# Seven products in place of eight for the gate and up projections, with the weights' sums formed in DRAM

## The chip, the cores and the metric

The kernel runs on one core of a Trainium2 chip. The metric is the device time of one execution in microseconds (us); the table below gives the three runs. A profiled execution of the same kernel, recorded by the hardware, supplies every row shown here.

## The reference, cut to what matters

The kernel computes one step of a one-layer hybrid encoder: an input projection, three mixers (window attention, gated delta rule, stick-breaking attention), an output projection, and a feed-forward network (FFN) with a causal depthwise convolution of three taps. The change concerns the last part:

```
h = x * (1 + scale_f(c)) + shift_f(c)
g = causal_dwconv3(h @ w_gate)                  # w_gate, w_up: 1024 x 2816
f = (silu(g) * (h @ w_up)) @ w_down             # w_down: 2816 x 1024
x = layer_norm2(alpha * x + gate_f(c) * f)
```

There are 2048 prompt tokens and 128 sample tokens (8 sequences of 16, each with its own convolution history), so 2176 tokens or 17 tiles of 128. All values are fp32. The last two rows of `h @ w_gate` of each sequence are outputs as well.

## The kernel before, in words

**Stages.** The program is a sequence of stages, each with its own buffers and one hand-written instruction list per engine; the engines meet at a barrier between stages. In order: front (input norm, modulation, input projection), window (L1480), delta (L2443), stick (L1873), mix-out (`stage_mix_out`, L808), FFN (`stage_ffn`, L1058). Order within a stage is that of the written lists; engines wait for one another on counting semaphores.

**How an fp32 product is formed.** Both operands are split into a rounded part (`high`, ScalarE) and the rest (`low`, VectorE: operand minus high). TensorE then runs three matmuls per block of 128: high x high, high x low, low x high (L1258, L1259, L1260 for gate and up; L1271 for down).

**Mix-out** forms x1 = LN1(...) and h tile by tile (17 tiles), writes x1 and h transposed to DRAM (`S["x1"]`, `S["h2T"]`, the latter stored by ScalarE's queue at L993). ScalarE rounds each tile of h (L991), GpSimd forms its low part (`low_of_h`, L897) and SP stores that to `S["h2T_low"]` (`store_low`, L866). GpSimd also computes the norm's reciprocal root. VectorE ends a tile's norm with TENSOR_SCALAR at L1028.

**FFN.** Tokens come in five groups of 3, 4, 4, 3 and 3 tiles (`TILES_OF`). For each group, 22 blocks of 128 channels follow one another. A block has, for gate and then up, 8 blocks of the inner dimension x 3 parts = 24 matmuls into one PSUM bank each. Per block SP loads 512 KB of w_gate and of w_up (`load_gu`), ScalarE rounds each (L1293), VectorE forms the low parts (L1355), ScalarE copies gate out of PSUM (L1314) and applies silu (L1319), VectorE does the three taps (L1402, then L1405 twice) and multiplies by up straight from PSUM (L1432) into `hidden`, which stays in SBUF. Then come 2 x 22 down steps (two halves of 512 output columns): SP loads 256 KB of w_down into a ring of four, ScalarE rounds it and the block of hidden (L1299 and below), VectorE forms the low parts (L1361, L1365), TensorE multiplies 3 parts for each tile of the group. The down results use four banks of their own (`ps_D`) and, in the second half, two of gate and up's. VectorE takes them out (L1453, L1456); the second norm of a group is spread over the next group's blocks, and for the last group it follows at the end. GpSimd loads h, its low part and x1 for each group, computes reciprocal roots and stores y.

The order of a unit of TensorE's work, and what it waits for:

```
pe.wait_ge(s["hidden_ready" if j else "raw_ready"], it * FC + (c + 1))   # bank free
pe.wait_ge(s[f"low_ready{j}"], it * FC + (c + 1))                        # weights split
for k in range(DC):
    pe.matmul(out, w_high, h_high, start=(k == 0), stop=False)
    pe.matmul(out, w_high, h_low, start=False, stop=False)
    last = pe.matmul(out, w_low, h_high, start=False, stop=(k == DC - 1))
```

**GpSimd around the window and delta stages.** At the end of GpSimd's list of the window stage, `build_delta_masks` builds the delta stage's masks. GpSimd's list of the delta stage (L2602 on) begins with three loads of small rows to all partitions (`a_log`, `dt_bias`, `norm_w`) on GpSimd's DMA queue, and waits for them; then each of 16 tiles and the samples has about ten GpSimd operations. SP loads the delta stage's tiles four ahead.

## Time and profile before

| | |
|---|---|
| runs | 3513.94, 3520.44, 3523.04 us, median 3520.44 |
| the profiled execution's own time | 3517.25 us |
| its span in the profile | 3515.6 us, mean granted TensorE clock 0.969 |
| TensorE busy | 3307.5 us (94%) |
| VectorE busy | 2050.3 us (58%) |
| ScalarE busy | 1436.4 us (41%) |
| GpSimd busy | 423.6 us (12%) |
| DMA | 138 GB/s over the span |
| window stage | from 717 to 843 us of the span |
| delta stage | 843 to 1352 |
| stick stage | 1352 to 1683 |
| mix-out | 1683 to 1913 |
| FFN | 1913 to 3515.6 |

The profile's page gives the busy time of each engine and its share of the span, the span in 40 slices, the chain of work that ended last, and the costliest groups of instructions. Matmuls overlap in the array, so a busy TensorE is not yet TensorE at its peak: the distance between two starts is the price of one, and its recorded duration is longer. Besides the page, the trace was asked for windows (busy time per engine in a stretch), groups by form, single instructions in order of time, and DMA issues. The program names in rows are those of the buffers (`h2T_group_high` is `hT_high` of the FFN).

### The profile page before, as it was taken

The numbers are of one execution on the slowest core, as the hardware profiler recorded it, in microseconds if no ns is written. First come the engines' busy times: TensorE is split into PE (matmuls) and PEld (weight loads), VectorE is DVE, ScalarE is ACT, GpSimd is POOL, SyncE is SP. The second block draws the span as 40 slices with busy tenths as digits, with TensorE's granted clock in tenths as the row PEclk, the third lists the DMA queues.
The fourth block names the chain that finished last, engine by engine and source line by source line (L and its number), as shares of the span: only waits on it lengthen the run. The fifth ranks groups of instructions, "written<-read, shape, count | busy, mean of one in ns | idle before, by whom it ended". The sixth has DMA issues, their size and how long they took to land. (4 is left out here: it accounts for less than half of the span.)

```text
span 3515.6 us, 63903 instructions
## 1 busy us (share of the span) xinstructions
PE 3307.5 (94%) x25781; PEld 2848.2 (81%) x25781; DVE 2050.3 (58%) x3393; ACT 1436.4 (41%) x2774; POOL 423.6 (12%) x653
## 2 busy tenths in 40 slices
PE   5999999976899998999896999999999999999997
PEld 3999999944888886666785997888888889988995
DVE  3555556654445445666786655555555556656755
ACT  2434444443344445666342334223432343343333
POOL 1000000021456552000133000000000000000000
PEclk8999999987899999999997999999999999999999
DMA  7577766742021114333466545344334433544532
GB/s 264 169 218 233 219 177 184 202 137 67 11 78 39 37 30 169 133 126 123 160 219 203 175 132 162 102 138 139 98 99 124 125 120 117 180 147 123 162 100 94
DMA packets 637954, 486.54 MB, mean 138 GB/s; under 512 B 63288, under 2 KB 581671, under 8 KB 637611
## 3 DMA queue, kind: packets, MB, share of 16 engines
q1 hardware_dynamic: 593080, 396.74, 37.7%
q0 software_dynamic: 23376, 65.93, 5.3%
q10 hardware_dynamic: 21216, 19.93, 1.8%
q8 instruction: 200, 3.28, 0.4%
q14 instruction: 82, 0.67, 0.1%
HBM read 397.51 MB, written 86.05 MB: 138 GB/s over the span
## 5 line engine op out<-in xcount | busy, mean ns | idle before, releaser
L1258 PE MATMUL ps_gate_up<-h2T_group_high,w_gate_up_high 128*128 128x384 f32 (+1 forms) x1760 | 627.9, 357 | 2.3 <-DVE w_gate_up_low L1355 2.3
L1259 PE MATMUL ps_gate_up<-h2T_group_low,w_gate_up_high 128*128 128x384 f32 (+1 forms) x1760 | 627.6, 357 | 0.0
L1260 PE MATMUL ps_gate_up<-h2T_group_high,w_gate_up_low 128*128 128x384 f32 (+1 forms) x1760 | 627.5, 357 | 0.0
L1258 PEld LDWEIGHTS ps_gate_up<-h2T_group_high,w_gate_up_high 128*128 128x128 f32 x1760 | 331.2, 188 | 29.9 <-issue 2.4
L1259 PEld LDWEIGHTS ps_gate_up<-h2T_group_low,w_gate_up_high 128*128 128x128 f32 x1760 | 331.2, 188 | 27.6
L1260 PEld LDWEIGHTS ps_gate_up<-h2T_group_high,w_gate_up_low 128*128 128x128 f32 x1760 | 331.2, 188 | 27.4
L1293 ACT ACTIVATE w_gate_up_high<-w_gate_up 128x1024 fp32r<-128x1024 f32 x220 | 233.1, 1059 | 176.8 <-PE ps_gate_up L1260 151.4
L1355 DVE TENSOR_TENSOR w_gate_up_low<-w_gate_up,w_gate_up_high 128x1024 fp32r<-128x1024 f32 x220 | 268.9, 1222 | 50.5 <-ACT w_gate_up_high L1293 50.4
L1361 DVE TENSOR_TENSOR w_down_low<-w_down_ring,w_down_high 128x512 fp32r<-128x512 f32 x220 | 152.2, 692 | 234.3 <-ACT w_down_high L1299 234.1
L458 PE MATMUL ps_feature<-hT_high,w_in_high 128*128 128x384 f32 (+1 forms) x816 | 271.8, 333 | 9.6 <-DVE hT_low L632 8.4
L460 PE MATMUL ps_feature<-hT_high,w_in_low 128*128 128x384 f32 (+1 forms) x816 | 266.7, 327 | 0.0
L459 PE MATMUL ps_feature<-hT_low,w_in_high 128*128 128x384 f32 (+1 forms) x816 | 266.7, 327 | 0.0
L1299 ACT ACTIVATE w_down_high<-w_down_ring 128x512 fp32r<-128x512 f32 x220 | 138.9, 632 | 286.0 <-PE ps_down L1271 215.1
L606 DVE TENSOR_TENSOR w_in_low<-w_in_ring,w_in_high 128x1024 fp32r<-128x1024 f32 (+1 forms) x150 | 170.0, 1140 | 125.0 <-ACT w_in_high L522 125.0
L1271 PE MATMUL ps_down<-w_down_high,hidden_high 128*128 128x512 f32 x528 | 212.9, 403 | 5.2 <-DVE gated_down L1453 3.5
L1271 PE MATMUL ps_down<-w_down_high,hidden_low 128*128 128x512 f32 x528 | 206.7, 391 | 0.0
L1271 PE MATMUL ps_down<-w_down_low,hidden_high 128*128 128x512 f32 x528 | 206.4, 391 | 0.0
L522 ACT ACTIVATE w_in_high<-w_in_ring 128x1024 fp32r<-128x1024 f32 (+1 forms) x150 | 148.4, 990 | 130.6 <-PE ps_token L478 89.0
L1314 ACT ACTIVATE gate_raw<-ps_gate_up 128x384 f32<-128x384 f32 (+2 forms) x110 | 56.4, 513 | 330.4 <-PE ps_gate_up L1260 330.4
L1402 DVE TENSOR_SCALAR gated_down<-gate_raw,ffn_taps 128x384 f32<-128x384 f32 (+2 forms) x110 | 47.6, 433 | 203.0 <-ACT gate_raw L1314 202.6
L458 PEld LDWEIGHTS ps_feature<-hT_high,w_in_high 128*128 128x128 f32 x816 | 154.5, 189 | 14.1 <-issue 12.4
L459 PEld LDWEIGHTS ps_feature<-hT_low,w_in_high 128*128 128x128 f32 x816 | 154.6, 189 | 0.0
(460 smaller groups left out, 6694.6 us busy)
## 6 DMA issues: line engine op xcount, KB each, us to landing
w_gate_up<-in_w_gate SPq DMA_DIRECT2D x110, 512.0 KB, 3.6
w_gate_up<-in_w_up SPq DMA_DIRECT2D x110, 512.0 KB, 3.7
w_down_ring<-in_w_down SPq DMA_DIRECT2D x220, 256.0 KB, 2.6
w_in_ring<-in_w_in SPq DMA_DIRECT2D x84, 512.0 KB, 4.3
w_ada_ring<-in_w_ada SPq DMA_DIRECT2D x48, 512.0 KB, 5.8
early_w_chunk<-in_cache_c_k SPq DMA_DIRECT2D x32, 512.0 KB, 6.5
early_w_chunk<-in_cache_c_v SPq DMA_DIRECT2D x32, 512.0 KB, 4.8
d_convT<-scratch_convT SPq DMA_DIRECT2D x17, 576.0 KB, 4.1
```

The costliest lines, as they stand in the source:

```text
L458: pe.matmul(out, high[:, cols], h_high, start=(k == 0), stop=False)
L459: pe.matmul(out, high[:, cols], h_low, start=False, stop=False)
L460: last = pe.matmul(out, low[:, cols], h_high, start=False, stop=(k == DC - 1))
L522: act.activation(w_high[:, u % SPLIT, 0:width], w[:, u % RAW, 0:width], ACT.Identity).then_inc(s["high_ready"], 1)
L606: dve.tensor_tensor(w_low[:, u % SPLIT, 0:width], w[:, u % RAW, 0:width], w_high[:, u % SPLIT, 0:width].bitcast(F32), ALU.subtract).then_i ...
L1258: pe.matmul(out, w_high, h_high, start=(k == 0), stop=False)
L1259: pe.matmul(out, w_high, h_low, start=False, stop=False)
L1260: last = pe.matmul(out, w_low, h_high, start=False, stop=(k == DC - 1))
L1271: last = pe.matmul(down_bank(half, t, tiles), h[:, j % WR, tok], w[:, j % WR], start=(c == 0 and part == 0), stop=(c == FC - 1 and part == 2))
L1293: act.activation(flat(wgu_high[:, c % 2, j]), flat(wgu[:, c % 2, j]), ACT.Identity).then_inc(s[f"high_ready{j}"], 1)
L1355: dve.tensor_tensor(flat(wgu_low[:, c % 2, j]), flat(wgu[:, c % 2, j]), flat(wgu_high[:, c % 2, j]).bitcast(F32), ALU.subtract).then_inc(s ...
L1361: dve.tensor_tensor(wd_low[:, j % WR], wd[:, j % WD], wd_high[:, j % WR].bitcast(F32), ALU.subtract).then_inc(s["wd_split"], 1)
```

## The change

**The FFN becomes two stages**, `stage_ffn_up` (all of gate, up, convolution and product) and `stage_ffn_down`, with a barrier between; `hidden` goes through DRAM (`S["hidden"]`, 22 x 128 x 2176).

**Gate and up by Strassen's seven products.** The inner dimension is halved (4 blocks of 128 each), the channels are halved (block c and block c + 11 form a pair), and the tokens come in three pieces, each of two halves of 368, 360 or 360 tokens. A unit is gate or up of one pair in one piece; units alternate gate, up, and a piece has 22 of them. A unit has seven products M5, M2, M3, M4, M1, M6, M7 of 4 blocks x 3 parts = 84 matmuls in five banks (M6 accumulates onto M3's bank, M7 onto M4's). The operands of the products are quarters of h and of the weights, or sums and differences of two quarters.

- Of the weights, the sums of the upper and lower inner halves and those of the two channel halves are formed once in DRAM (`S["w_row_sums"]`, `S["w_col_sums"]`): four DMAs from DRAM to DRAM (`copy_first_part`) stand at the end of GpSimd's window list, four accumulating DMAs (`add_second_part`, the addend read from DRAM) in GpSimd's delta list at steps 2, 5, 8 and 11. SP loads per unit two blocks of row sums, two quarters of weights and one block of column sums, 1.5 MB together. One difference of two quarters is formed by VectorE (L1384).
- Of h, GpSimd forms five sums and differences for each piece (L1169, L1174, L1179). ScalarE rounds and VectorE takes the rest of seven operands. h is therefore no longer split in mix-out: `low_of_h`, `store_low` and the rounding at L991 go, with `S["h2T_low"]`.
- Results: ScalarE copies M5 and M2 out of PSUM, VectorE forms six sums per unit with one PSUM operand each (L1397). `first_early`, `second_early` and so on name them.
- ScalarE does the convolution's first tap, VectorE the two others for two blocks (L1446, four instructions per pair), ScalarE silu, and GpSimd the product of the two branches over 2 x 736 elements (L1215). GpSimd also keeps the convolution's history.
- In the last piece `sample_rows` and the samples' taps come on top.

**Down** (`stage_ffn_down`) takes groups of 4, 4, 4, 3 and 2 tiles, loads 256 KB of w_down and the block of hidden for each of the 2 x 22 steps into rings of eight, splits four ahead, and uses four banks for each half. The norm of a group is spread over the next group's steps, the outputs of the convolution rows are turned at the start.

**Smaller things**: three unused masks among the constants go; the selection constants live in the front stage only.

The diff, cut to its core:

```diff
-            def low_of_h(n, slot, uses):
-                pool.wait_ge(s["high_ready"], n + 1)
-                pool.wait_ge(low_stored[slot], uses * 16 + 16)
...
-                act.activation(flat(hT_high, slot), flat(hT, slot), ACT.Identity).then_inc(s["high_ready"], 1)
...
-def stage_ffn(nc, K, IN, OUT, S):
+def stage_ffn_up(nc, K, IN, S, w_sums, last_raw):
+    PIECES = ((0, 368), (736, 360), (1456, 360))
...
+            sp.wait_ge(w_sums["added"], 64)
...
+            def gate_hidden(g):
+                n = PIECES[g // PAIRS][1]
+                pool.wait_ge(s["silu_done"], 2 * g + 2)
+                pool.wait_ge(s["added"], 6 * (2 * g + 1) + 6)
+                pool.tensor_tensor(up[:, :, 0:2 * n], up[:, :, 0:2 * n], conv[:, :, 0:2 * n], ALU.mult
+                                   ).then_inc(s["hidden_ready"], 1)
...
+                for i in range(PRODUCTS):
+                    pe.wait_ge(s["low_ready"], 4 * u + LOW_OF[i])
+                    if u % PER == 0:
+                        pe.wait_ge(s["x_low_ready"], PRODUCTS * p + i + 1)
...
+                    if i == M6:
+                        pe.wait_ge(s["added"], 6 * u + 1)
+                    if i == M7:
+                        pe.wait_ge(s["added"], 6 * u + 2)
+                    out = ps[:, BANK_OF[i], 0:n]
+                    for k in range(HALF_K):
...
+            for u in range(UNITS):
+                g, p, ahead, ends = pair_of(u), piece_of(u), u + 1 < UNITS, ends_piece(u)
+                if u:
+                    first_early(u - 1)
+                low(u, 4)
+                if is_up(u):
+                    convolve(g)
+                first_late(u)
...
+                if ahead:
+                    low(u + 1, 1)
+                    difference(u + 1)
+                second_early(u)
...
+def stage_ffn_down(nc, K, IN, OUT, S, last_raw):
+    TILES_OF = (4, 4, 4, 3, 2)
+    RING, SPLIT = 8, 4
...
+def copy_first_part(pool, n, w_sums, IN, S):
+    total, first, _ = weight_sum(n, IN, S)
+    pool.dma_start(total, first).then_inc(w_sums[f"copied{n}"], 16)
...
+def add_second_part(pool, n, w_sums, IN, S):
+    total, _, second = weight_sum(n, IN, S)
+    pool.wait_ge(w_sums[f"copied{n}"], 16)
+    pool.dma_start(total, second, accum_op=ALU.add, max_dma_last_dim=4 * D_FF // 2).then_inc(w_sums["added"], 16)
...
             build_delta_masks(pool, M)
+            for n in range(4):
+                copy_first_part(pool, n, w_sums, IN, S)
...
+                if k in (2, 5, 8, 11):
+                    add_second_part(pool, (k - 2) // 3, w_sums, IN, S)
```

Three places show what the change does to the order. The first is VectorE's list of before in the FFN, one channel block of 384 tokens (`gated_down` serves as the convolution's buffer, `gate_raw` is gate's result, `w_gate_up_low` the weights' low parts):

```order
L1402 TENSOR_SCALAR gated_down<-gate_raw,ffn_taps 128x384
L1405 SCALAR_TENSOR_TENSOR gated_down<-gate_raw,ffn_taps,gated_down 128x384 x2
L1427 COPY ffn_hist<-gate_raw 128x2
L1355 TENSOR_TENSOR w_gate_up_low<-w_gate_up,w_gate_up_high 128x1024
L1432 TENSOR_TENSOR hidden<-gated_down,ps_gate_up 128x384
L1355 TENSOR_TENSOR w_gate_up_low<-w_gate_up,w_gate_up_high 128x1024
```

The second is VectorE's list after the change, one up unit of the first piece (`up_post` holds gate's results, the convolution and up's results; `const_gates` holds M5, M2 and two partial sums; `ps_products` is PSUM). The rows are `first_early` of the gate unit, the split of the M6 and M7 weights, the taps, `first_late`, the next unit's first split and difference, `second_early`, `diagonal_part`, the second split, and `second_late` with the third split behind it:

```order
L1397 TENSOR_TENSOR up_post<-ps_products,const_gates 128x368
L1377 TENSOR_TENSOR up_w_low<-up_w_raw,up_w_high 128x1024
L1446 SCALAR_TENSOR_TENSOR up_post<-up_post,ffn_taps 128x736 x4
L1397 TENSOR_TENSOR up_post<-const_gates,ps_products 128x368
L1377 TENSOR_TENSOR up_w_low<-up_w_raw,up_w_high 128x1024
L1384 TENSOR_TENSOR up_w_diff<-up_w_raw 128x512
L1397 TENSOR_TENSOR up_post<-const_gates,ps_products 128x368
L1397 TENSOR_TENSOR const_gates<-ps_products,const_gates 128x368
L1377 TENSOR_TENSOR up_w_low<-up_w_raw,up_w_high 128x1024
L1397 TENSOR_TENSOR const_gates<-ps_products,const_gates 128x368
L1397 TENSOR_TENSOR up_post<-const_gates,ps_products 128x368
L1377 TENSOR_TENSOR up_w_low<-up_w_diff,up_w_high 128x512
```

Six sums of 368 out of PSUM take the place of the one product of 384 per block, and a unit's splits are three of 1024 and one of 512 for two blocks of channels. TensorE's seventh product waits for `second_early`, which stands behind the taps.

The third is GpSimd's list from the window stage into the delta stage after the change (`delta_run_sum` is the last of the masks):

```order
L2694 AFFINE_SELECT delta_run_sum<-delta_run_sum 128x128
L1724 DMA scratch_w_row_sums<-in_w_gate 128x11264
L1724 DMA scratch_w_col_sums<-in_w_gate 1024x1408
L1724 DMA scratch_w_row_sums<-in_w_up 128x11264
L1724 DMA scratch_w_col_sums<-in_w_up 1024x1408
L1744 UNCONDITIONAL_BRANCH
L1744 ISA x5
L2856 UNCONDITIONAL_BRANCH
L2859 DMA d_a_log<-in_b_a_log 128x6
L2859 DMA d_dt_bias<-in_b_dt_bias 128x6
L2859 DMA d_norm_w<-in_b_norm_w 128x64
```

The four copies now stand on GpSimd's queue between the masks and the delta stage's three small rows; before, nothing stood there.

## Rows read from the trace of the kernel before

**Rows 1.** Windows: from:to, length; PE, PEld, DVE, ACT, POOL busy; clock; DMA; GB/s.
```profile
1683.00:1913.00 230.00, 205.18 (x952) 169.90 (x952) 186.14 (x177) 88.34 (x170) 63.02 (x69) 0.94 0.61 193
1924.20:3491.20 1567.00, 1561.82 (x7524) 1361.43 (x7524) 913.45 (x1563) 583.14 (x902) 19.94 (x27) 1.00 0.43 132
3491.20:3515.60 24.40, 2.58 (x23) 1.94 (x22) 14.47 (x20) 2.56 (x2) 2.75 (x5) 0.68 0.22 73
```

**Rows 2.** Matmuls in order of time: start, us, what; 256, 384 and 512 columns.
```profile
639.77 0.28 PE L460 MATMUL ps_feature<-hT_high,w_in_low 128*128 128x256 f32 x1
...
640.85 0.28 PE L460 MATMUL ps_feature<-hT_high,w_in_low 128*128 128x256 f32 x1
...
1949.01 0.33 PE L1260 MATMUL ps_gate_up<-h2T_group_high,w_gate_up_low 128*128 128x384 f32 x1
...
1953.16 0.33 PE L1260 MATMUL ps_gate_up<-h2T_group_high,w_gate_up_low 128*128 128x384 f32 x1
...
2229.82 0.39 PE L1258 MATMUL ps_gate_up<-h2T_group_high,w_gate_up_high 128*128 128x512 f32 x1
...
2242.52 0.39 PE L1260 MATMUL ps_gate_up<-h2T_group_high,w_gate_up_low 128*128 128x512 f32 x1
```

**Rows 3.** The chain of waits: one stretch of the down projection, four tiles.
```profile
2446.23 59.85 PE ps_down L1271 x264
```

**Rows 4.** Groups of instructions by form: count, busy, mean ns, idle before.
```profile
L1355 DVE TENSOR_TENSOR w_gate_up_low<-w_gate_up,w_gate_up_high 128x1024 fp32r<-128x1024 f32 x220 | 268.9, 1222 | 50.5 <-ACT w_gate_up_high L1293 50.4
...
L1293 ACT ACTIVATE w_gate_up_high<-w_gate_up 128x1024 fp32r<-128x1024 f32 x220 | 233.1, 1059 | 176.8 <-PE ps_gate_up L1260 151.4 <-DMA w_gate_up<-in_w_gate 15.0 <-DMA w_gate_up<-in_w_up 10.3
...
L1405 DVE SCALAR_TENSOR_TENSOR gated_down<-gate_raw,ffn_taps,gated_down 128x512 f32<-128x512 f32 x88 | 66.2, 752 | 6.6
...
L1432 DVE TENSOR_TENSOR hidden<-gated_down,ps_gate_up 128x384 f32<-128x384 f32 x66 | 36.5, 552 | 31.2 <-PE ps_gate_up L1260 31.2
...
L897 POOL TENSOR_TENSOR h2T_tile_low<-h2T_tile,h2T_tile_high 128x1024 f32<-128x1024 f32 x17 | 40.4, 2378 | 5.8 <-ACT h2T_tile_high L991 5.8
...
L1259 PEld LDWEIGHTS ps_gate_up<-h2T_group_low,w_gate_up_high 128*128 128x128 f32 x1760 | 331.2, 188 | 27.6
```

**Rows 5.** VectorE, then GpSimd, in order of time, in the delta stage.
```profile
1003.37 0.15 DVE L3188 TENSOR_TENSOR d_factor_logs<-d_sums,d_norm_logs 128x6 f32<-128x6 f32 x1
1003.44 0.97 DVE L3189 TENSOR_TENSOR d_minus_gc<-d_norm_logs,d_sums 128x6 f32<-128x6 f32 x1
...
1002.42 3.90 POOL L2641 TENSOR_TENSOR d_minus_L<-d_matrices,delta_level_T 128x384 f32<-128x384 f32 x4
```

**Rows 6.** Timeline and one row of windows, last mixed tile to first gate matmul.
```profile
1893.55 2.82 DVE L1028 TENSOR_SCALAR x_tile<-x_tile,ln_mean_var,ln_rstd 128x1024 f32<-128x1024 f32 x1 [1.08 <-POOL ln_rstd L129]
...
1905.66 2.33 POOL L897 TENSOR_TENSOR h2T_tile_low<-h2T_tile,h2T_tile_high 128x1024 f32<-128x1024 f32 x1 [5.81 <-ACT h2T_tile_high L991]
...
1913.00 0.39 SPq L1151 DMA_DIRECT2D w_gate_up<-in_w_gate  x1
...
1913.00:1924.20 11.20, 2.52 (x44) 2.44 (x45) 1.94 (x4) 1.06 (x1) 6.92 (x12) 0.50 1.07 267
```

**Rows 7.** Timeline of GpSimd from masks to delta; two rows of windows.
```profile
758.62 0.29 POOL L2438 TENSOR_SCALAR_AFFINE_SELECT delta_run_sum<-delta_run_sum 128x128 f32<-128x128 f32 x1
...
843.87 0.61 POOL L2603 DMA_DIRECT2D d_a_log<-in_b_a_log  x1 [84.95 <-POOLq L1490]
...
849.44 0.20 POOL L2622 TENSOR_TENSOR d_soft_in<-d_zero,d_zba 128x6 f32<-128x6 f32 x1 [3.39 <-DMA d_norm_w<-in_b_norm_w]
...
720.00:740.00 20.00, 9.43 (x92) 6.70 (x93) 9.33 (x24) 5.93 (x26) 9.64 (x30) 0.54 1.07 316
780.00:800.00 20.00, 20.00 (x220) 13.56 (x214) 15.60 (x35) 13.76 (x57) 0.00 (x0) 1.00 0.11 41
```

**Rows 8.** DMA issues: size of one, median us to landing.
```profile
w_down_ring<-in_w_down SPq DMA_DIRECT2D x220, 256.0 KB, 2.6
...
scratch_h2T<-h2T_tile ACTq DMA_DIRECT2D x17, 512.0 KB, 4.4
```

More of the change, by code:

```diff
@@ L1123, in stage_ffn @@
+        loaded = [signal(nc, ctx, "down", f"loaded{b}") for b in range(RING)]
+        x_loaded = [signal(nc, ctx, "down", f"x_loaded{b}") for b in range(2)]
         block = ctx.enter_context(nc.Block())
@@ L1168, in _ @@
-            sp.wait_ge(s["rows_stored"], 64)
+            for n in range(FGROUPS * STEPS):
+                it, j = n // STEPS, n % STEPS
+                half, c, r = j // FC, j % FC, n % RING
+                if n >= RING:
+                    sp.wait_ge(s["wd_split"], n - RING + 1)
+                    sp.wait_ge(s["hidden_split"], n - RING + 1)
+                sp.dma_start(wd[:, r], IN["w_down"][0, c * P:(c + 1) * P, half * 512:half * 512 + 512]).then_inc(loaded[r], 16)
+                sp.dma_start(hid[:, r, 0:TILES_OF[it] * P], S["hidden"][c, :, BEFORE[it] * P:BEFORE[it + 1] * P]
+                             ).then_inc(loaded[r], 16)
@@ new lines, in _ @@
+            turn_last(range(0, 16))
+            for n in range(FGROUPS * STEPS):
+                if n == 4:
+                    pe.wait_ge(s["last_copied"], 1)
+                    turn_last(range(16, FC))
+                it, j = n // STEPS, n % STEPS
+                half, c, tiles = j // FC, j % FC, TILES_OF[it]
+                pe.wait_ge(s["wd_split"], n + 1)
+                pe.wait_ge(s["hidden_split"], n + 1)
+                if c == 0 and it:
+                    pe.wait_ge(s["down_copied"], 2 * BEFORE[it - 1] + (half + 1) * TILES_OF[it - 1])
+                if c == 0 and half == 1 and it == 0:
+                    pe.wait_ge(s["last_copied"], 2)
+                for t in range(tiles):
+                    tok = slice(t * P, (t + 1) * P)
+                    for part, (h, w) in enumerate(((act_high, wd_high), (act_high, wd_low), (act_low, wd_high))):
+                        last = pe.matmul(ps_D[:, half, t], h[:, n % SPLIT, tok], w[:, n % SPLIT],
+                                         start=(c == 0 and part == 0), stop=(c == FC - 1 and part == 2))
+                    if c == FC - 1 and t < tiles - 1:
+                        last.then_inc(s["down_done"], 1)
+                last.then_inc(s["step_done"], 1)
@@ L1339, in _ @@
+            for n in range(FGROUPS * STEPS):
+                round_step(n)
+                if n in (1, 6):
+                    part = int(n == 6)
+                    c0, c1 = (0, 16 * P) if part == 0 else (16 * P, D_FF)
+                    act.wait_ge(s["last_ps"], part + 1)
+                    act.activation(out_rows[:, c0:c1], ps_D[0:NL, 1].rearrange("p a b -> p (a b)")[:, 0:c1 - c0], ACT.Identity
+                                   ).then_inc(s["last_copied"], 1)
         @block.vector
```

905 lines of the change are left out of this document (528 added, 377 removed).

## The prediction, made before the changed kernel ran

> **What bounds the kernel now.** I read the busy times by stretch first, then the matmuls one by one, then the groups of instructions by form, and last the places the change touches. In the feed-forward stage TensorE is busy 1561.8 of 1567.0 us at full clock, VectorE 913 and GpSimd 20 [rows 1]: the stage is bound by TensorE. A matmul's duration is latency; its price is the distance between starts [rows 2]: 256 columns 1.08/9 = 0.120 us, 384 columns 4.15/24 = 0.173, 512 columns 12.70/56 = 0.227. That is a line of about 0.042 us per 100 columns with a small fixed part, so fewer columns are worth nearly their share. The down projection runs at the same 0.227 (264 matmuls in 59.85 us) though TensorE tests two semaphores every 12 matmuls [rows 3]: satisfied waits are free.
>
> The code has 1056 gate/up matmuls in each of three groups of 384 tokens and two of 512, and 2244 down matmuls: 3168 x 0.173 + 2112 x 0.227 + 2244 x 0.227 = 548 + 479 + 509 = 1536 us. The stretch is 1567 long [rows 1], so 31 us are waits and slow clock.
>
> **The change part by part.** All against the profiled execution (span 3515.6, run 3517.3); the median of the runs is 3520.4, so I add 4.8 at the end.
>
> *Matmuls.* One unit is 7 products x 4 blocks x 3 parts = 84 matmuls over two channel blocks and two token halves; 22 units per piece, 1848 matmuls, in pieces of 368, 360 and 360 columns. On the line above these take 0.166 and 0.163 us: 1848 x 0.166 + 3696 x 0.163 = 909 us in place of 1027. **-118.** Down stays at 509.
>
> *Do the other engines keep up?* A unit lasts 84 x 0.163 = 13.7 us on TensorE. VectorE, scaled by width from [rows 4], needs in a gate unit 3 x 1.22 + 2 x 0.61 (splits and difference) + 6 x 0.52 (sums out of PSUM) = 8.0 us; in an up unit also four convolution steps of 720, 4 x 1.06: 12.2 us. ScalarE needs 3.5 x 1.06 + 2 x 0.5 + up to 3.2 = 8.0 at most. GpSimd's product over 1440 elements is 2.38 x 1440/1024 = 3.3 us for each pair of units. I followed one up unit: `second_early`, on which the seventh product waits, comes about 10.5 us after the unit starts, and the seventh product is due at 11.8. So no wait in most units, with 1.3 us to spare. Bounds: 0 if ever later work fits too, 40 if each of 33 up units is 1.2 late. I take **+5**, for the last piece, whose convolutions have six more instructions, and the units in which GpSimd forms the next sums.
>
> *GpSimd against VectorE.* In the delta stage a VectorE instruction of 6 elements that reads two SBUF operands takes 0.15 us when GpSimd is at an instruction's boundary and 0.97 when it begins just after one; it then ends with GpSimd's [rows 5]. I price such pairs as one after the other. The 3.3 us product falls at the start of a gate unit, which has 5.7 us of slack, so it is hidden; if that slack went, it would cost 33 x 3.3 = 109. The Trainium skill (SBUF — State Buffer, Who interferes with whom) says that a VectorE instruction with two SBUF inputs contends with a GpSimd instruction that reads SBUF, the shared ports being an exclusive lock. It speaks against moving the product to GpSimd; the trace agrees (0.97 against 0.15). By the rule alone the sum would be no other; taken as free sharing, the start below would be 9 us shorter.
>
> *Start of the stage.* Mix-out loses GpSimd's low part: in the last tile TENSOR_SCALAR (2.82) overlaps it and the low part (2.33) stands in front of the last store [rows 6]. The h2T store now ends the stage (4.4 to land [rows 8]): **-4**. The tiles before are bound by TensorE: nothing. Then 1.6 MB of weights and 3.0 MB of x must land before the first product, where before a first matmul came 11.2 us after the first load; at the 267 GB/s of that stretch [rows 6] 17 us, with latency 19. GpSimd's five sums of 1472 (3.4 each) and VectorE's seven rests (1.76 each) and three other splits (2.4) exclude one another: 17 + 15 = 32, then a last product, about 35 until unit 0 ends, of which 14 are its own. 19 + 35 - 14 = 40 against 11.2: **+29** (bounds +18, all overlapped, to +40).
>
> *Two piece boundaries.* VectorE has 7 x 1.72 = 12.0 more, and GpSimd's diagonal 3.3 shuts it out: 15.3 against the slack of an up and a gate unit (1.5 + 5.7): 8 us each, **+17** (0 to 30).
>
> *Up to down.* After the last product: VectorE 0.5, GpSimd 3.3, a store of 0.7 MB about 4, the barrier 2 (as between mix-out and here), the first ring pair 3 to 4 (2.6 for w_down alone [rows 8]), splits 2, and some us at the lower clock (the granted clock was 0.50, its level of 1.2 GHz, over the 11.2 us of such a gap [rows 6]). **+18** (12 to 25).
>
> *Down.* The waits of the fused stage (half groups sharing banks) go: **-31**. hidden now comes from DRAM, twice: 512 KB per 2.72 us = 193 GB/s with four tiles, 385 KB per 1.36 us = 289 with two; the best stretch moves 316 [rows 7]. VectorE in the two-tile group has 44 x 0.92 of splits and about 20 of the group before, against 60 on TensorE. **+11** (0 to 40). The tail has two tiles in place of three: 24.4 [rows 1] becomes about 20, **-4**.
>
> *The sums in DRAM.* Four copies, 23.1 MB, leave on GpSimd's queue after the masks, at 759; in the delta stage GpSimd's three small rows are queued behind them, and its first instruction waits for those rows (849.4 [rows 7]). At 316 GB/s they end at 832 and cost nothing. If reading and writing DRAM halves that, 759 + 146 = 905: +56, nothing on the path being done meanwhile. No row shows a large DRAM-to-DRAM copy; I take **+6**, near the fast row, since at that time only some 40 GB/s else is asked [rows 7]. The four additions run beside 450 us of delta stage, whose loads are four tiles ahead: **+4** (0 to 20) for GpSimd's issues and late loads.
>
> Sum: -118 + 5 - 4 + 29 + 17 + 18 - 31 + 11 - 4 + 6 + 4 = -67. 3515.6 - 67 = 3448.6, and with 4.8 about **3453** for the median.
>
> **The rivals.**
>
> *A, cheaper.* The copies are hidden, GpSimd and VectorE overlap better at the start and the boundaries: -10 -10 -10 and -5 in down, 3418. For it: GpSimd also waits for VectorE, so I may count a pair twice. Against: [rows 5].
>
> *B, VectorE late in every up unit.* 12.2 of 13.7 us leaves little for drains and semaphores; from 1.5 us of them on, TensorE waits for `second_early`. At 1.2 us per pair 33 x 1.2 = +40: 3493. Against: in [rows 4] the idle time before the dependent L1405 is 6.6 us over 88.
>
> *C, slower: the copies hold GpSimd's queue.* Place: the delta stage's first rows, and its 512-byte loads beside the copies. From 23.1 MB / (849 + 78 - 759 us) = 137 GB/s downward the loss is over 73 us, and the gain is gone; at 100 GB/s the copies end at 990, +141: 3588. For it: every byte crosses DRAM twice. Against: 316 GB/s seen with smaller pieces. The Trainium skill (DMA: Bandwidth & Descriptors, Queues, rings and completion order) says that each DMA engine goes round the queues packet by packet; by that the delta loads would share with the copies rather than wait for their end, while the three rows, on the copies' own queue, would wait. No run here shows it.
>
> *D, the change does not do what it says.* If the weight load, whose rows are 188 ns [rows 4], set the pace, 5544 x 0.188 = 1042 us would be no gain: 3453 + 133 = 3586. Against: 256 columns follow at 0.120 [rows 2].
>
> **How the numbers follow.** Forecast (3435 to 3475) 0.51, A 0.15, B 0.19, C 0.10, D 0.02, and 0.03 for stalls elsewhere. What a measurement of this kernel can tell from no change is about 0.3%, 10.6 us: faster means below 3510, slower above 3531. Forecast, A and nine tenths of B are faster: 0.83. The mild ends of B and C lie within: 0.06. C's main part, D and the rest: 0.11. The range takes A with 3 us to spare and B with the copies' middle cost: 3415 to 3510, leaving out 0.17 above and a little below.
>
> **What would show it.** Right: matmul starts 0.163 apart, the up stage about 985 us from barrier to barrier, TensorE waiting some 35 us in its first unit and 8 at units 22 and 44, a gap of 18 before down, down at 0.227. Wrong: a row in which GpSimd's first delta instruction waits tens of us for d_norm_w (C); seventh products waiting for VectorE in each up unit (B); starts at 0.188 (D); the down ring's loads late for ScalarE in every step, which I hold for unlikely.

## The result, and the profile after

The changed kernel takes **3500.65 us** (median of four runs, 3495.99 to 3504.74) against 3520.39 us beside it: ratio 0.9949, 95% interval 0.9934 to 0.9964. It is faster, by 20 us where 67 were forecast. The time lies in the range (3415 to 3510), near its upper end.

The first part of the changed kernel's page, its span and the busy time per engine:

```profile
span 3502.3 us, 65716 instructions
...
PE 3212.2 (92%) x26045; PEld 2852.6 (81%) x26045; DVE 2223.8 (63%) x3347; ACT 1511.4 (43%) x2844; POOL 609.0 (17%) x785
```

TensorE is 95 us less busy than before, VectorE 174 us and GpSimd 185 us more, and the span is only 13 us shorter. To see where the rest went I cut the span at four rows that SP issues: the first and the last store of the delta stage's result (`d_mix`), the first load of the up stage, the first of the down stage. Timeline of SP in the changed kernel (start, duration, issue):

```profile
975.26 0.38 SPq L2806 DMA_DIRECT2D scratch_mixT<-d_mix  x1
...
1396.55 0.38 SPq L2806 DMA_DIRECT2D scratch_mixT<-d_mix  x1
...
1955.65 0.92 SPq L1127 DMA_DIRECT2D up_w_raw<-scratch_w_row_sums  x2
...
2952.26 0.35 SPq L1533 DMA_DIRECT2D w_down_ring<-in_w_down  x1
```

And the first two of these in the kernel before (its third is the 1913.00 of [rows 6]):

```profile
976.65 0.38 SPq L2550 DMA_DIRECT2D scratch_mixT<-d_mix  x1
...
1348.54 0.38 SPq L2550 DMA_DIRECT2D scratch_mixT<-d_mix  x1
```

So the delta stage, which the change does not mean to touch, went from 371.9 to 421.3 us: **+49.4**. Stick and mix-out went from 564.5 to 559.1, and the feed-forward part from 1602.6 (1913.0 to 3515.6) to 1546.6: **-56.0**. The whole difference, -13.3, is these and -1.4 before the first store.

What happens in the delta stage, at the first of the four additions. Timeline of GpSimd, then of VectorE:

```profile
974.84 1.38 POOL L1731 DMA_DIRECT2D scratch_w_row_sums<-in_w_gate  x1
975.71 4.38 POOL L2897 TENSOR_TENSOR d_minus_L<-d_matrices,delta_level_T 128x384 f32<-128x384 f32 x4
...
1000.05 1.00 POOL L2897 TENSOR_TENSOR d_minus_L<-d_matrices,delta_level_T 128x384 f32<-128x384 f32 x1 [12.79 <-DVE d_matrices L3467]
1007.07 0.99 POOL L2906 TENSOR_TENSOR d_inverse_first<-d_minus_L,delta_ident 128x384 f32<-128x384 f32 x1 [6.01 <-issue]
...
975.07 5.04 DVE L3445 TENSOR_TENSOR d_factor_logs<-d_sums,d_norm_logs 128x6 f32<-128x6 f32 x1
```

In the waits of GpSimd over the delta stage (total, times, longest) and among the DMA issues of 970 to 1010 us (size, us to landing):

```profile
POOL d_inverse_first L2906 <- issue: 27.0, 4, 7.3
```

```profile
scratch_w_row_sums<-in_w_gate POOLq DMA_DIRECT2D x1, 5632.0 KB, 32.1
```

The addition is issued at 974.84 and lands 32.1 us later, at 1006.94. `d_inverse_first` stands behind a drain that follows the first mask; it waits 6.0 us for nothing that the profile names and starts at 1007.07, 0.13 us after the landing. At the other additions the issue plus the landing gives 1096.99, 1188.57 and 1279.27, and the instruction starts at 1097.19, 1188.75 and 1279.42. The second row of interest is VectorE's: 5.04 us for six elements, an instruction that took 0.81 in most steps before. It ends at 980.11, with GpSimd's four masks behind the issue (975.71 + 4.38), and so looks like a longer case of [rows 5]; why it waits there for all four is not shown.

In the feed-forward part, windows in the columns of [rows 1]: load of the first operands, first unit, turn from up to down, down, tail.

```profile
1955.65:1978.29 22.64, 2.53 (x44) 2.45 (x45) 5.49 (x5) 6.07 (x5) 6.20 (x5) 0.50 0.97 282
1978.29:2011.50 33.21, 20.40 (x84) 18.68 (x85) 31.48 (x19) 11.09 (x12) 18.13 (x6) 0.78 0.15 42
2943.80:2975.90 32.10, 17.77 (x70) 12.46 (x71) 7.00 (x11) 7.51 (x11) 6.02 (x7) 0.84 0.78 291
2975.90:3482.90 507.00, 500.73 (x2196) 411.31 (x2196) 355.77 (x570) 234.46 (x431) 13.66 (x17) 1.00 0.69 230
3482.90:3502.30 19.40, 0.00 (x0) 0.00 (x0) 10.01 (x14) 0.00 (x0) 2.05 (x4) 0.63 0.13 54
```

The first and the last matmul of a unit of 84 with 360 columns:

```profile
2361.36 0.33 PE L1275 MATMUL ps_products<-up_x_high,up_w_high 128*128 128x360 f32 x1
...
2375.05 0.33 PE L1279 MATMUL ps_products<-up_x_high,up_w_low 128*128 128x360 f32 x1
```

TensorE's waits in the up stage:

```profile
PE ps_products L1275 <- DVE up_x_low L1389: 23.2, 5, 12.9
PE ps_products L1275 <- DVE up_post L1397: 16.0, 11, 4.2
```

The 83 distances between those two matmuls are 0.165 us each. The last rows say that TensorE waits for the rests of h in the first unit, and for VectorE's sums in eleven places: once at each piece start, and units 7, 9, 11 and 13 of the first two pieces.

### The profile page after: what moved, and what is told of

The parts are those of the page before. It is cut to its first block and busy times, and to the rows that moved or that the text cites. A ratio compares the mean times of both kernels' runs of the same rounds, so it can differ in the third digit from the quotient of the medians.

```text
span 3502.3 us, 65716 instructions
## 1 busy us (share of the span) xinstructions
PE 3212.2 (92%) x26045; PEld 2852.6 (81%) x26045; DVE 2223.8 (63%) x3347; ACT 1511.4 (43%) x2844; POOL 609.0 (17%) x785
## 5 line engine op out<-in xcount | busy, mean ns | idle before, releaser
L1275 PE MATMUL ps_products<-up_x_high,up_w_high 128*128 128x360 f32 (+1 forms) x1848 | 613.4, 332 | 44.2 <-DVE up_x_low L1389 23.2
L1279 PE MATMUL ps_products<-up_x_high,up_w_low 128*128 128x360 f32 (+1 forms) x1848 | 611.4, 331 | 0.0
L1277 PE MATMUL ps_products<-up_x_low,up_w_high 128*128 128x360 f32 (+1 forms) x1848 | 609.8, 330 | 0.0
L1275 PEld LDWEIGHTS ps_products<-up_x_high,up_w_high 128*128 128x128 f32 x1848 | 350.5, 190 | 50.6 <-issue 41.2
L1279 PEld LDWEIGHTS ps_products<-up_x_high,up_w_low 128*128 128x128 f32 x1848 | 350.8, 190 | 0.0
L1277 PEld LDWEIGHTS ps_products<-up_x_low,up_w_high 128*128 128x128 f32 x1848 | 350.2, 190 | 0.0
L1377 DVE TENSOR_TENSOR up_w_low<-up_w_raw,up_w_high 128x1024 fp32r<-128x1024 f32 x198 | 298.1, 1506 | 70.0 <-ACT up_w_high L1292 70.0
L1292 ACT ACTIVATE up_w_high<-up_w_raw 128x1024 fp32r<-128x1024 f32 x198 | 205.8, 1054 | 194.0 <-PE ps_products L1279 167.9
L1215 POOL TENSOR_TENSOR up_post<-up_post 128x1440 f32<-128x1440 f32 (+1 forms) x33 | 126.6, 3835 | 464.1 <-DVE up_post L1397 464.1
L1602 PEld LDWEIGHTS ps_down<-w_down_high,hidden_high 128*128 128x128 f32 x748 | 140.7, 188 | 47.0 <-DVE w_down_low L1635 17.5
L1602 PEld LDWEIGHTS ps_down<-w_down_high,hidden_low 128*128 128x128 f32 x748 | 140.9, 188 | 29.4
```

What stands on the lines that cost most here:

```text
L1275: pe.matmul(out, w_high[:, i, cols], x_high[:, i, k, 0:n], start=(k == 0 and i not in (M6, M7)), stop=False, skip_group_check=True)
L1277: pe.matmul(out, w_high[:, i, cols], x_low[:, i, k, 0:n], start=False, stop=False, skip_group_check=True)
L1279: last = pe.matmul(out, w_low[:, i, cols], x_high[:, i, k, 0:n], start=False, stop=(k == HALF_K - 1), skip_group_check=True)
L1292: act.activation(w_slots(w_high, batch), w_operand(u, batch), ACT.Identity).then_inc(s["high_ready"], 1)
L1377: dve.tensor_tensor(w_slots(w_low, batch), w_operand(u, batch), w_slots(w_high, batch).bitcast(F32), ALU.subtract).then_inc(s["low_ready"], 1)
L1602: last = pe.matmul(ps_D[:, half, t], h[:, n % SPLIT, tok], w[:, n % SPLIT], start=(c == 0 and part == 0), stop=(c == FC - 1 and part == 2))
```

## The experiments

Each kernel is the changed one with the edit shown. e1 to e11 were run once each, e12 and e13 five times. The table gives the stretches between the four rows above and the span.

| kernel | delta | stick, mix-out | up | down | span |
|---|---|---|---|---|---|
| before | 371.9 | 564.5 | | | 3515.6 |
| the change | 421.3 | 559.1 | 996.6 | 550.0 | 3502.3 |
| e1 semaphore | 387.5 | 557.0 | 996.8 | 550.4 | 3462.1 |
| e2 no additions | 372.7 | 557.8 | 996.3 | 550.3 | 3448.3 |
| e4 later, drain | 446.1 | 556.0 | 998.6 | 550.1 | 3546.9 |
| e5 later, semaphore | 426.6 | 557.2 | 995.7 | 550.8 | 3505.4 |
| e6 in stick | 372.7 | 606.0 | 996.3 | 550.8 | 3495.5 |
| e7 sums in gate units | 419.5 | 556.8 | 988.7 | 550.5 | 3486.3 |
| e8 late x1 | 420.8 | 556.1 | 998.2 | 546.8 | 3495.5 |
| e9 product on VectorE | 419.3 | 557.3 | 994.8 | 551.3 | 3496.0 |
| e10 halves | 377.9 | 557.6 | 997.0 | 550.6 | 3454.6 |
| e11 plain copies | 408.9 | 556.0 | 996.6 | 550.3 | 3497.1 |
| e12 all four | 379.0 | 556.8 | 993.9 | 546.5 | 3452.6 |
| e13 sums held | 377.3 | 557.9 | 990.6 | 546.6 | 3443.8 |

A stretch that an edit does not touch repeats within 3 us; the part before the first `d_mix` store varies by 7, so verdicts go by stretches. (In e4, e5 and e10 to e13 an addition or copy already falls ahead of that store: it comes at 996.0 in e4 and 985.4 in e11, so that some 20 and 10 us of their loss stand in front of the column.)

### What holds the delta stage: e1, e2, e4, e5

e1 replaces the drain by a semaphore that the mask sets:

```diff
...
-                mask_L(n, 0)
-                pool.drain()
+                mask_L(n, 0).then_inc(s["L_first"], 1)
+                pool.wait_ge(s["L_first"], n + 1)
```

> The changed kernel, but the drain between GpSimd's first mask (d_minus_L) and d_inverse_first in each delta step is replaced by a semaphore that the mask sets and GpSimd itself waits for. Theory 1 (a drain on GpSimd behind an accumulating DMA holds the queue until that DMA has landed): the four stalls of 6 to 7.3 us before d_inverse_first (27.0 us together) go, the last d_mix store comes at about 1369 instead of 1396.6, span about 3475. Rival 1 (GpSimd's instructions are fetched late while the additions fill the DMA engines): the stalls stay, span 3502. Rival 2 (the delta stage's own loads come late beside the additions): they stay too, 3502.

3464.75 us, span 3462.1: the four stalls are gone, and the delta stage is 33.8 us shorter, 7 more than the stalls themselves. The order of the two instructions is as well kept by the semaphore, so it was the drain that waited for the DMA. Rivals 1 and 2 expected no change; they fall for these 33.8 us. What stays is the VectorE row, unchanged, and what comes to light is a little of rival 2: GpSimd now waits for late loads, four times, where the changed kernel has no such wait.

```profile
970.18 5.04 DVE L3445 TENSOR_TENSOR d_factor_logs<-d_sums,d_norm_logs 128x6 f32<-128x6 f32 x1
```

```profile
POOL d_soft_in L2878 <- DMA d_zba<-scratch_zba: 6.1, 4, 2.1
```

e2 takes the additions out:

```diff
-                if k in (2, 5, 8, 11):
-                    add_second_part(pool, (k - 2) // 3, w_sums, IN, S)
...
-            sp.wait_ge(w_sums["added"], 64)
```

> The changed kernel without the four accumulating DMAs and the wait for them, so the sums hold their first parts only: part of the computation is left out. All theories: the delta stage is as before the change, last d_mix store at about 1347 (it starts 3 us earlier), span 3502 - 49 = about 3453. It is the floor for the other three runs. If the additions are not the cause, the store stays near 1396 and the span at 3502.

3450.64 us, span 3448.3, delta 372.7. The additions cost 48.6 us in all: 33.8 go with the drain, 14.8 stay without it.

e4 keeps the drain and moves the call:

```diff
                 if exists(k + 2):
                     square(k + 2)
+                if k in (2, 5, 8, 11):
+                    add_second_part(pool, (k - 2) // 3, w_sums, IN, S)
...
-                if k in (2, 5, 8, 11):
-                    add_second_part(pool, (k - 2) // 3, w_sums, IN, S)
```

> The changed kernel with the drain kept, but each addition issued some 16 us before the drain of the same step (behind d_squares) instead of 26 us before it. Theory 1: the drain waits for the landing, 32.4 us after the issue, so each stall grows from 6.75 to about 19 us; the 5 us VectorE instruction at the issue becomes short, a gain of 4; net 4 x (12.5 - 4) = +34, span about 3536. Rival 1 and rival 2 (fetch, loads late): the traffic is the same, the stall does not follow the issue, span 3486 to 3502.

3549.12 us, span 3546.9. Its GpSimd waits:

```profile
POOL d_inverse_first L2906 <- issue: 88.9, 4, 24.6
```

22.2 us a stall where 19 were expected: the stall follows the issue, as only theory 1 has it. It turns the gain of the whole change into a loss of 31 us by span.

e5 has both edits.

> Both edits: the semaphore in place of the drain, and the addition issued behind d_squares, where GpSimd has nothing to do for 12 us and VectorE's instructions read PSUM. Theory 1 with theory 2 (the rest of the cost is the port: VectorE's d_factor_logs of 5.04 us instead of 0.8 while GpSimd writes the descriptors): neither stall, last d_mix store at about 1350, span about 3456. If theory 2 is wrong and the remaining 4 to 5 us per addition come from the traffic: span as in the first run, about 3475.

3507.61 us, span 3505.4: a miss, and on both branches. VectorE's 5 us instruction is gone, yet the kernel is 43 us slower than e1. GpSimd's waits, and of the DMAs from 955 to 1000 us the queues (packets, MB, share; q0 is GpSimd's, q1 SP's) and the issues (size, us to landing):

```profile
POOL d_soft_in L2878 <- DMA d_zba<-scratch_zba: 66.0, 5, 19.2
```

```profile
q0 software_dynamic: 1040, 5.77, 64.1%
q1 hardware_dynamic: 1712, 0.99, 8.2%
...
scratch_w_row_sums<-in_w_gate POOLq DMA_DIRECT2D x1, 5632.0 KB, 33.2
d_convT<-scratch_convT SPq DMA_DIRECT2D x1, 576.0 KB, 22.0
d_zba<-scratch_zba SPq DMA_DIRECT2D x1, 198.0 KB, 23.2
```

The two queues from 976 to 988 us, while both have work, and the second load in the kernel before (860 to 1340 us, median):

```profile
q0 software_dynamic: 414, 2.33, 95.1%
q1 hardware_dynamic: 415, 0.21, 9.0%
```

```profile
d_zba<-scratch_zba SPq DMA_DIRECT2D x14, 198.0 KB, 4.4
```

The delta stage's loads of a tile are issued at 970.7 and 971.1, and GpSimd needs the second at 978.5. They take 22 and 23 us beside the addition in place of 4 to 5, and land at 992.7 and 994.3, when the addition (issued at 959.74) lands at 992.9. A packet of the addition carries 5.5 KB, one of the loads 0.6, and in those 12 us the two queues moved one packet for one: the loads got a tenth of the bytes. Rival 2 is real. It stayed hidden in the changed kernel because the addition there leaves 3.5 us after the loads of its step, and because the next step's loads come in while GpSimd stands at the drain.

### The rest of the additions' cost: e6, e10, e11

e6 issues the four in the stick stage instead of the delta stage, with the drain there replaced in the same way:

```diff
...
-                pool.drain()
+                pool.wait_ge(s["part_added"], m + 1)
 
             for m in range(M):
                 add_part(m)
+                if m in (1, 4, 7, 10):
+                    add_second_part(pool, (1, 4, 7, 10).index(m), w_sums, IN, S)
...
-                if k in (2, 5, 8, 11):
-                    add_second_part(pool, (k - 2) // 3, w_sums, IN, S)
```

> The changed kernel with the four additions issued in the stick stage (behind GpSimd's 2nd, 5th, 8th and 11th partial sum) instead of the delta stage, and the drain behind each partial sum there replaced by a semaphore. Theory 1 with 2: the additions cost what stands behind their issue (drain, port, loads about to be used), and the stick stage has none of it: delta as without additions (last d_mix store about 1344), the stick stage no longer than before, span about 3450, against 3502 for the change and 3462 for the semaphore alone. Rival (23 MB of accumulating traffic costs wherever it is, 10 us or more each): span 3480 or more, in the stick stage.

3497.82 us, span 3495.5: a miss. Delta is at 372.7, but the stick stage is 48 us longer. Its TensorE waits hold a line that the changed kernel has not:

```profile
PE ps_shared L2414 <- DMA early_w_chunk<-in_cache_c_k: 37.8, 5, 16.6
```

The sample caches are loaded there just in time as well. Neither of the two stages tried is a free place: here too loads came late while the additions ran.

e10 keeps the delta stage and e1's semaphore, cuts the additions into eight halves (`add_half` is `add_second_part` on one half of a sum's rows) and issues each when the loads of its step have landed:

```diff
                 if exists(k + 1):
                     log_diag(k + 1)
+                if k in range(2, 10):
+                    add_half(pool, k - 2, w_sums, IN, S)
...
-            sp.wait_ge(w_sums["added"], 64)
+            sp.wait_ge(w_sums["added"], 128)
```

> The changed kernel with the semaphore in place of the drain and the additions cut into eight halves, one in each of the steps 2 to 9, issued behind d_log_diag_low, just after the step's loads have landed. Lock and late loads (theory 2 and rival 2, each alone where its condition holds): a half of 16 us is over before the next loads are issued, and VectorE's d_factor_logs does not fall on the issue, so neither costs: from the first to the last d_mix store 373 to 380 us, against 421 for the change, 387 for the semaphore alone, 373 without additions. Rival (each issue costs some 3.5 us whatever stands beside it): eight of them, 387 + 14 = about 400.

3456.92 us, span 3454.6, delta 377.9: within the 373 to 380 of the theory, 5 us above no additions. So neither the traffic as such nor a fixed price per issue holds the stage. No VectorE row of 5 us is left, and the 5 us that remain are about what GpSimd still waits for two late loads:

```profile
POOL d_soft_in L2880 <- DMA d_zba<-scratch_zba: 6.0, 2, 4.6
```

Place and size were changed together; which of the two counts for more was not tested.

e11 asks whether the drain waits for accumulating DMAs alone: the kernel of e4 with `accum_op` taken out, and with it the limit on a row's length (`max_dma_last_dim`):

```diff
-    pool.dma_start(total, second, accum_op=ALU.add, max_dma_last_dim=4 * D_FF // 2).then_inc(w_sums["added"], 16)
+    pool.dma_start(total, second).then_inc(w_sums["added"], 16)
```

> The kernel of the run after_square_drain (drain kept, issue some 13 us before it) with the four accumulating DMAs replaced by plain copies of the same bytes from DRAM to DRAM: the sums are not formed, part of the computation is left out. If the drain waits for any DMA that GpSimd issued, it waits here for the landing too, some 21 to 24 us after the issue as the first of the four copies at the end of the window stage: stalls of 8 to 12 us before d_inverse_first. If only an accumulating DMA holds a drain: no such stall, and only the loads may come late.

3499.49 us. Timeline of GpSimd at the first copy, then the landings of the four, and from 950 to 990 us the first copy's (size, us) and GpSimd's queue (packets, MB, share):

```profile
958.07 0.59 POOL L1731 DMA_DIRECT2D scratch_w_row_sums<-in_w_gate  x1
...
968.18 1.00 POOL L2897 TENSOR_TENSOR d_minus_L<-d_matrices,delta_level_T 128x384 f32<-128x384 f32 x1 [9.53 <-DVE d_matrices L3467]
...
980.59 0.99 POOL L2906 TENSOR_TENSOR d_inverse_first<-d_minus_L,delta_ident 128x384 f32<-128x384 f32 x1 [11.40 <-issue]
```

```profile
DMA to landing us min/median/max: 21.1/22.2/23.3
...
scratch_w_row_sums<-in_w_gate POOLq DMA_DIRECT2D x1, 5632.0 KB, 22.3
...
q0 software_dynamic: 144, 5.77, 44.4%
```

Issued at 958.07, landed 22.3 us later at 980.37, and `d_inverse_first` at 980.59: 11.4 us held. The drain waits for a plain copy as well. What accumulating alone costs e11 does not tell: without the limit the same bytes go in 144 packets in place of 1040.

### The feed-forward part: e7, e8, e9

e7 moves four of GpSimd's sums by one unit:

```diff
-                    if u % PER in (7, 9):
-                        x_difference(p + 1, M3 if u % PER == 7 else M4)
-                    if u % PER in (11, 13):
-                        x_add(p + 1, M6 if u % PER == 11 else M7)
+                    if u % PER in (8, 10):
+                        x_difference(p + 1, M3 if u % PER == 8 else M4)
+                    if u % PER in (12, 14):
+                        x_add(p + 1, M6 if u % PER == 12 else M7)
```

> The changed kernel with GpSimd's four sums of h for the next piece in gate units 8, 10, 12 and 14 instead of up units 7, 9, 11 and 13. Theory 3 (a sum shuts VectorE out for 3.3 us, and only an up unit has no slack for it): the eight units of 14.9 to 15.2 us come down to 13.9 to 14.2, span shorter by about 9, 3493. Rival (GpSimd's product of 4.2 us and the sum of 3.3 in the same unit exceed the slack of 5.7 us): gate units 8 to 14 become 1 to 2 us longer instead, span 3500 to 3505.

Up stage 988.7, 7.9 shorter, and no unit above 14.1 us but the first of each piece. The waits for `up_post`, eleven before, are three:

```profile
PE ps_products L1275 <- DVE up_post L1397: 10.1, 3, 4.2
```

Theory 3 holds: a sum is free in a gate unit and costs about 1 us in an up unit.

e8 adds one wait to GpSimd's list of the down stage:

```diff
             pool.drain()
+            pool.wait_ge(s["step_done"], 8)
             load_x(0)
             load_x(1)
```

> The changed kernel with the down stage's loads of x1 and of the norm's rows (5 MB on GpSimd's queue, first used some 60 us later) behind the eighth down step instead of at the start. Theory 4 (they share the DMA engines with the first ring pairs, which land every 4 us instead of every 1.3): the gap from the last product to the first unbroken down matmuls falls from 32 us to about 22, span about 3492. Rival (the gap is the store of hidden, the barrier and the clock): unchanged, 3502.

Down is 3.3 us shorter, where 10 were expected. TensorE's waits for the split operands between 2950 and 2990 us, in the change and in e8:

```profile
PE ps_down L1602 <- DVE hidden_low L1638: 5.8, 5, 2.5
```

```profile
PE ps_down L1603 <- DVE hidden_low L1639: 2.2, 1, 2.2
```

So the late loads held TensorE for 3.6 us and no more, and these are gone. The rest of the turn is in both kernels: the first down matmul starts 14.9 us after the last product's in the change and 14.7 in e8, and right behind it the matmuls are slow. Two matmul rows of e8, then windows in the columns of [rows 1], of e8 and of the change:

```profile
2957.27 0.63 PE L1603 MATMUL ps_down<-w_down_high,hidden_high 128*128 128x512 f32 x1
...
2959.83 0.63 PE L1603 MATMUL ps_down<-w_down_high,hidden_high 128*128 128x512 f32 x1
```

```profile
2951.00:2965.00 14.00, 11.76 (x40) 8.90 (x38) 7.33 (x12) 8.33 (x13) 0.00 (x0) 0.65 0.98 350
```

```profile
2959.00:2962.00 3.00, 3.00 (x9) 2.37 (x8) 0.00 (x0) 0.59 (x2) 0.00 (x0) 0.51 1.02 385
```

Six distances in 2.56 us are 0.427 each in place of 0.227: the granted clock is 0.65 on average over these 14 us and at its lower level, 1.2 GHz, at their start, after the gap in which TensorE had next to nothing to do. In the change it is 0.51 from 2959 to 2962, so the slow stretch is not new in e8.

e9 moves the product of the two branches to VectorE:

```diff
-                    if g:
-                        gate_hidden(g - 1)
                     history(g)
...
                 if is_up(u):
                     convolve(g)
+                elif u:
+                    gate_hidden(g - 1)
                 first_late(u)
```

> The changed kernel with the product of the two branches on VectorE (1.72 us per pair by width, behind the M6/M7 split of the gate unit) instead of GpSimd (3.84). Prediction's theory (VectorE is shut out while GpSimd multiplies, and a gate unit has slack for either): up stage the same within 5 us, VectorE's busy time there the same within 20 us though it has 57 us more work, span 3498 to 3502, 2 us of it from the shorter last product. Rival (GpSimd's product runs beside VectorE free of charge, so that moving it adds 57 us of VectorE work): VectorE's busy time up by 50, TensorE waits in gate units, span 3510 or more.

Up stage 994.8, 1.8 us shorter. Windows from 2007 to 2900 us, of the change and of e9 (columns as in [rows 1]; DVE and POOL are the third and fifth):

```profile
2007.00:2900.00 893.00, 874.52 (x5217) 870.04 (x5216) 686.14 (x878) 403.87 (x512) 196.30 (x139) 0.99 0.48 144
```

```profile
2007.00:2900.00 893.00, 875.07 (x5227) 870.59 (x5226) 700.18 (x910) 404.30 (x514) 69.25 (x112) 0.99 0.47 143
```

GpSimd is 127 us less busy, VectorE 14 more, though its 32 products of 1.67 us are 53 us of new work. VectorE's groups in these windows show where the other 39 us were, of the change and of e9:

```profile
L1377 DVE TENSOR_TENSOR up_w_low<-up_w_raw,up_w_high 128x1024 fp32r<-128x1024 f32 x187 | 281.5, 1505 | 66.8 <-ACT up_w_high L1292 66.8
```

```profile
L1367 DVE TENSOR_TENSOR up_w_low<-up_w_raw,up_w_high 128x1024 fp32r<-128x1024 f32 x187 | 243.4, 1302 | 67.0 <-ACT up_w_high L1282 67.0
```

38 of them lie in the splits of the weights, which read two SBUF operands and took 0.2 us longer each, in the mean, while GpSimd had the product. The prediction's theory holds: the product on GpSimd is nearly no relief, and neither place matters for the time.

### A better version: e12, e13

e12 puts e10, e7, e8 and e9 together.

> The changed kernel with the eight halves behind d_log_diag_low and the semaphore, GpSimd's sums of h in gate units, the down stage's x1 loads behind step 8, and the product of the branches on VectorE. By the stages measured so far, from the change's span of 3502: -45 (delta), -8 (up), -3 (down), -2 (product) = about 3444 span, 3446 time, ratio to before 0.979. Rival (the parts meet: VectorE has the product in the gate units where the sums of h now shut it out for 3.3 us): up stage at 995 instead of 987, time 3455.

3451.67 us, ratio to before 0.9822 (0.9809 to 0.9836). The rival's figure came, up is 993.9, but not where it was said: the gate units are at 13.9 to 14.2, and the units with waits are again 7, 9, 11 and 13, at 14.7 to 15.0. Waits for `up_post` are back at eleven:

```profile
PE ps_products L1265 <- DVE up_post L1387: 13.2, 11, 2.8
```

With the product gone from GpSimd's list, nothing held the sums of the gate unit back, and they ran ahead into the up unit. e13 adds the wait that the product had brought:

```diff
+                    if u % PER in (8, 10, 12, 14):
+                        pool.wait_ge(s["added"], 6 * (u - 1) + 6)
```

> The kernel of the run with all four edits, with one wait more: before each of the four sums of h in gate units 8 to 14 GpSimd waits for the last sum of the up unit before (first_early). In the run with all four the product no longer stood in front of the sums in GpSimd's list, so they ran ahead into the up units, which stayed at 14.7 to 15.0 us. If that is why: units 7 to 14 at 13.9 to 14.2 us, up stage at 987 instead of 993.9, span 3446, time about 3445. If the product on VectorE is why: unchanged, 994 and 3452.

**3445.92 us** (3442.01 to 3446.55), ratio to before 0.9805 (0.9792 to 0.9818); three such waits are left:

```profile
PE ps_products L1267 <- DVE up_post L1389: 10.1, 3, 4.2
```

Up is 990.6 where 987 were expected: the units of the first piece take 14.2 us here and 14.0 in e7, a difference that kernels with the same up stage show as well (e1 and e2); its cause stays open. The other edits with the product left on GpSimd were not tried together.

## Why the prediction was off

Forecast were -67 us of span, measured -13: of the 54 between them one term makes 45. Term by term, forecast and measured:

- *Matmuls* -118: a unit with 360 columns is 83 distances of 0.165, not 0.163, one with 368 up to 0.169. With 920 us for the 5544 matmuls it is -107; the line between 256 and 384 columns was good to 1.5%.
- *Waits in the up stage* +5: eight units 0.7 to 1.2 us longer than the others, +8; in the units of GpSimd's sums, as said, but none in the last piece. Rival B did not come: all others take 13.9 to 14.2 us.
- *Start* +29: the first matmul 22.6 us after the first load and a first unit of 33.2 us. 22.6 - 11.2 + 33.2 - 14.2 = +30.
- *Two piece boundaries* +17: 22.5 and 22.3 us in place of 13.9, +17.0.
- *Up to down* +18: 32.1 us with 48 matmuls of down (10.9 us of work) in them, +21.
- *Fused waits* -31, *down* +11, *tail* -4: 507.0 us from 2975.9 for the 2196 matmuls left (498.5 at 0.227) is +8.5, so the fused waits are gone as forecast; the tail is 19.4 in place of 24.4, -5.
- *Mix-out* -4: -5.4, together with stick.
- *Copies* +6: 0. The last of the four lands 76.6 us after its issue at 760.1, at 837, ahead of the delta stage's first GpSimd instruction. 23.1 MB in that time are 301 GB/s, the fast end of the bounds, and rival C has nothing left:

```profile
DMA to landing us min/median/max: 20.7/49.3/76.6
```

- *Additions* +4 (0 to 20): **+49**. This is the step that failed.

The sum of the measured terms is -107 + 8 + 30 + 17 + 21 - 31 + 8.5 - 5 - 5.4 + 0 + 49.4 = -14.5, with the 1.4 us ahead of the first store -15.9, against -13.3 by span. Without the additions (e2) the span is 3448.3; the forecast was 3448.6. That agreement is luck: +6 for the copies and +4 for the additions were too dear, the matmuls, the waits in up and the turn to down too cheap. That 3500.65 lies in the range is luck as well: the range was drawn up to there for rival B and for dear copies, and neither came.

The failed sentence read: "The four additions run beside 450 us of delta stage, whose loads are four tiles ahead: **+4** (0 to 20) for GpSimd's issues and late loads." Three things are wrong in it. First, it counts the issue, 1.3 us, and not what stands behind the DMA on its own queue: each delta step has a drain on GpSimd, it comes 26 us after the issue, and it waits until the DMA has landed at 32 us (e1, e4: 33.8 us). I had asked of the copies what is queued behind them, and not of the additions. Second, it leaves out VectorE held beside GpSimd, which I had priced elsewhere: right behind the issue a VectorE instruction with two SBUF operands takes 5 us (in e5, where no such instruction stands behind the issue, none does). Four of these at some 4.2 us more than usual are 17, and e1 waits for late loads another 6.1, together more than the 14.8 that e1 leaves; how the 14.8 divide is not shown. e10, which has no long row and 6.0 of late loads, gets 10 of them back. Third, the loads are four tiles ahead by the tile's number, but SP issues a tile's load only some 8 us before GpSimd reads it, since it waits for a buffer: e5 shows what that costs when an addition is in front (66 us of GpSimd's waiting).

Where the Trainium skill was drawn on, these runs bear it out: that a VectorE instruction with two SBUF inputs contends with GpSimd's reads (SBUF — State Buffer, Who interferes with whom) is what e9 shows, 39 us of VectorE's busy time set free. The same section says that DMA never contends with a compute engine. As a statement on ports no run here speaks against it; but an engine can wait for its own DMA, as GpSimd did at the drain (27 us of stalls in all). That a DMA of GpSimd has its descriptors written by GpSimd itself is stated on the same page (SBUF — State Buffer, SBUF: two separate sides); whether the 5 us come from it, no run here shows. The rule cited for rival C, that each DMA engine goes round the queues packet by packet (DMA: Bandwidth & Descriptors, Queues, rings and completion order), agrees with e5: 415 packets of the loads beside 414 of the addition, and as theirs are a tenth the size, a tenth of the bytes. I had read it as an even share.

## What to carry to other kernels

A DMA issued from GpSimd is not gone from its list once issued: look for the next drain behind it, and for what reads SBUF on VectorE beside it. A drain that only orders two instructions of GpSimd can be a semaphore instead, which here was worth 34 us, more than the whole change had brought. Before a large transfer is put beside a stage, look not at how many tiles ahead a load is but at how long before its use it is issued. Cutting the transfer into pieces that are over before the next load, and placing them behind one, left 5 of 49 us here.

## What the runs showed of the hardware that was not expected

- A GpSimd drain is held until the DMAs that GpSimd issued have landed, accumulating (32 us for 5.8 MB) or plain (21 to 23 us for the same): the instruction behind it started 0.13 to 0.20 us after each addition's landing, and 0.2 after the first copy's. GpSimd's other instructions between issue and drain ran on.
- An accumulating DMA of 5.8 MB from DRAM to DRAM, in 1040 packets, takes 32 us; a plain copy of the same bytes beside the same stage, in 144 packets, takes 22. Whether the accumulation or the packets make the difference was not tested.
- A load of 198 KB took 23 us beside the addition, five times its 4.4: while both ran, the queues of the two moved packet for packet (415 and 414 in 12 us), and the load landed 1.4 us behind the addition.
- After the 15 us gap ahead of the down stage, in which TensorE ran little, the granted clock was at its lower level, 1.2 GHz: matmuls of 512 columns came 0.427 us apart in e8 in place of 0.227. With the loads out of the way TensorE got 3.3 us back, of the 10 expected.
